# Norm sums of four blocks at once, on quarters of TensorE's columns

## What was changed

The norm sums of `diff` (512 tokens, once) and of the three hand-overs (two halves of 256 tokens each) are computed in another way. Four blocks of squares go at once to TensorE, each multiplied by a matrix of ones 32 columns wide, into rows 0 to 31, 32 to 63, 64 to 95 and 96 to 127 of one bank; a second group of four adds to the first. ScalarE copies the 128 rows to SBUF (`part_copy`), and one last product with a matrix of 1/128 (`last_stat`) joins the four sums; the scales of the roots go from 1/D to 4/D. The last product of the first half stands behind block 5 of the second half; that of the second half, and that of `diff`, stands ahead of block 3 of the unit that follows. In the hand-over ScalarE's copy of the first half comes after input 2 of the second half, and its root moves from after input 4 to after input 5.

```diff
@@ ScalarE
+            def part_copy(event, half):
+
+                act.wait_ge(part_done, PARTS[event, half] + 1)
+                tok = slice(0, T) if half is None else HALF[half]
+                nc.scalar.activation(psq[:, tok], OUT[:, :] if half is None else PART_HALF[half],
+                                     ACT.Copy).then_inc(part_ready, 1)
...
                 for half in range(2):
                     for k in range(KT):
                         half_input(following, k, half)
                         if half == 0 and k == 2:
                             half_root("post_" + name, D, 1)
-                        if half == 1 and k == 4:
-                            half_root(following, D, 0)
+                        if half == 1 and k == 2:
+                            part_copy(following, 0)
+                        if half == 1 and k == 5:
+                            half_root(following, D / 4, 0)
...
                 elif name in HALVED:
+                    part_copy(name, 1)
                     hi(c + 3)
-                    half_root(name, D, 1)
+                    half_root(name, D / 4, 1)
                 else:
                     root("final" if name == "diff" else name, D)
                     hi(c + 3)
                 if name == "diff":
+                    part_copy(name, None)
                     joint_root()
@@ TensorE
-            def gemm(c, x_hi, x_lo, ready, count, j=0):
+            def gemm(c, x_hi, x_lo, ready, count, j=0, midway=None):
...
                 for k in range(nk):
+                    if midway is not None and k == 3:
+                        last_stat(midway, None if midway == "diff" else 1)
                     pe.wait_ge(ready, count + k + 1)
...
                             half_block(c, k, tok, half and k == KT - 1)
+                        if half and k == lag + 3:
+                            last_stat(name, 0)
                         if k >= lag:
-                            half_stat(name, half, [SQUARES[name][:, k - lag, tok]], k - lag, KT)
+                            if (k - lag) % 4 == 3:
+                                part_stat(name, half, (k - lag) // 4)
                             if half == 0 and k == lag:
                                 pe.wait_ge(lo_ready, c + 2)
                             half_block(c + 1, k - lag, tok, half and k == KT + lag - 1)
...
+            def part_stat(event, half, group):
+
+                tok = slice(0, T) if half is None else HALF[half]
+                to = OUT[:, :] if half is None else PART_HALF[half]
+                if half != 1 and group == 0:
+                    stat_free(event)
+                for j in range(4):
+                    k = 4 * group + j
+                    if half == 0:
+                        pe.wait_ge(sq_first, HALF_SQ[event] + k + 1)
+                    else:
+                        pe.wait_ge(sq_ready, SQ_FIRST[event] + k + 1)
+                    mm = nc.tensor.matmul(to[32 * j:32 * (j + 1), :], ones[:, 0:32], SQUARES[event][:, k, tok],
+                                          start=(group == 0), stop=(group == 1))
+                if group == 1:
+                    mm.then_inc(part_done, 1)
+
+            def last_stat(event, half):
+
+                tok = slice(0, T) if half is None else HALF[half]
+                pe.wait_ge(part_ready, PARTS[event, half] + 1)
+                nc.tensor.matmul(STATB[:, :] if half is None else STAT_HALF[half], mean_p[:, :], psq[:, tok],
+                                 start=True, stop=True).then_inc(sum_first if half == 0 else sum_ready, 1)
...
                         gemm(c + 1, H_HI, H_LO, h_ready, count)
-                        stat_of_squares(name, [SQUARES[name][:, k, :] for k in range(KT)])
+                        for group in range(2):
+                            part_stat(name, None, group)
```

More of the change, by code:

```diff
@@ L169, in program @@
             X_FIRST[n] = KT * len(X_FIRST)
+    PARTS, parts_n = {}, 0
+    for n in ["diff"] + HALVED:
+        for half in ((None,) if n == "diff" else (0, 1)):
+            PARTS[n, half] = parts_n
+            parts_n += 1
     T_FIRST = {n: KT * i for i, n in enumerate(n for n in stages if n in CHAINED)}
@@ L344, in program @@
         EARLY_HALF = [bank[3], bank[4]]
+        PART_HALF = [STATB[:, HALF[1]], OUT[:, HALF[0]]]
         DOTS = [bank[3], bank[4], bank[5], bank[6]]
@@ L364, in program @@
         sq_ready, mean_ready = sem("sq_ready"), sem("mean_ready")
+        part_done, part_ready = sem("part_done"), sem("part_ready")
         tok_step, tok_spread = sem("tok_step"), sem("tok_spread")
@@ L1309, in joint_scale @@
                 dve.wait_ge(sum_ready, STAT["diff"] + 1)
-                chain(nc.vector.scalar_tensor_tensor(mean_sq[:, :], STATB[:, :], 1.0 / D, rstd2[:, :], ALU.mult, ALU.mult))
+                chain(nc.vector.scalar_tensor_tensor(mean_sq[:, :], STATB[:, :], 4.0 / D, rstd2[:, :], ALU.mult, ALU.mult))
                 nc.vector.tensor_tensor(mean_sq[:, :], mean_sq[:, :], rstd2[:, :], ALU.mult).then_inc(mean_ready, 1)
@@ L2326, in _ @@
                             first_units(name, c, h0)
-                            gemm(c + 2, H_HI, H_LO, h_ready, h0)
+                            gemm(c + 2, H_HI, H_LO, h_ready, h0, midway=name if name in HALVED else None)
                             gemm(c + 3, H_HI, H_LO, h_ready, h0)
@@ L2396, in _ @@
                         else:
-                            gemm(c + i, H_HI, H_LO, h_ready, h0)
+                            gemm(c + i, H_HI, H_LO, h_ready, h0, midway=name if i == 2 else None)
                         if i == KT:
@@ L2404, in _ @@
                     first_units(name, c, h0)
-                    gemm(c + 2, H_HI, H_LO, h_ready, h0)
+                    gemm(c + 2, H_HI, H_LO, h_ready, h0, midway=name)
                     gemm(c + 3, H_HI, H_LO, h_ready, h0)
```

## The computation

```python
def rms_norm(x, gain, eps=RMS_EPS):
    xf = x.astype(jnp.float32)
    y = xf * lax.rsqrt(jnp.mean(xf * xf, axis=-1, keepdims=True) + eps)
    return (y * gain.astype(jnp.float32)).astype(x.dtype)

def second_block(...):
    h = x
    for l in range(DEPTH):
        if l < N_A_LAYERS:
            a = diff_attention(rms_norm(h, a_norm_pre[l]), ...)
            h = h + rms_norm(a, a_norm_post[l])
        else:
            if l == N_A_LAYERS:
                k_sh, v_sh, c_sh = shared_kv(h, kv_norm, w_kvf, b_f)
            j = l - N_A_LAYERS
            a = forgetting_attention(rms_norm(h, b_norm_pre[j]), ...)
            h = h + rms_norm(a, b_norm_post[j])
        f = conv_ffn(rms_norm(h, ffn_norm_pre[l]), ...)
        h = h + rms_norm(f, ffn_norm_post[l])
    return h
```

## Where the time went without the edit

| | before |
|---|---|
| runs, us | 3217.30, 3217.35, 3218.54 |
| median, us | 3217.35 |
| span of the profiled execution, us | 3216.7 |
| TensorE busy | 3158.3 us (98%) |
| VectorE busy | 1744.4 us (54%) |
| ScalarE busy | 1160.1 us (36%) |
| GpSimd busy | 534.5 us (17%) |
| chain that ended last | TensorE 86%, VectorE 7%, issue 3%, ScalarE 3% |
| granted TensorE clock, mean | 0.993 of full speed |

### Its profile

The page is one execution under the profiler, slowest core; times in us unless marked ns, Lnnn a source line. Parts: engine busy times, 40 slices in busy tenths (PEclk is TensorE's granted clock), DMA queues, the critical chain, the costliest instruction groups (busy, mean ns, idle before and its releaser), DMA issues.

```text
span 3216.7 us, 42242 instructions
## 1 busy us (share of the span) xinstructions
PE 3158.3 (98%) x14778; PEld 2537.6 (79%) x14778; DVE 1744.4 (54%) x2707; ACT 1160.1 (36%) x1880; POOL 534.5 (17%) x482
## 2 busy tenths in 40 slices
PE   8999999999999999999999999999999999999998
PEld 6888876788888888776888878668888886778887
DVE  4434477543445434585543453557656546586474
ACT  4323246322223222354322232644324335443242
POOL 0000336200020000265100030231000422310004
PEclk9999999999999999999999999999999999999999
DMA  4355331333333333321333323112333231223332
GB/s 122 97 143 148 95 108 36 89 97 93 98 98 93 104 91 106 80 60 47 94 104 90 108 76 118 47 55 77 107 88 102 66 103 40 60 72 104 92 96 81
DMA packets 528363, 288.01 MB, mean 90 GB/s; under 512 B 13603, under 2 KB 520198, under 8 KB 528256
## 3 DMA queue, kind: packets, MB, share of 16 engines
q1 hardware_dynamic: 523648, 273.32, 29.4%
q0 software_dynamic: 4608, 13.30, 1.4%
HBM read 284.30 MB, written 10.02 MB: 91 GB/s over the span
## 4 chain that ended last, share of the span: by engine, by line
PE 86%; DVE 7%; issue 3%; ACT 3%; POOL 1%; DMA 0%; DVEq 0%; ACTq 0%; POOLq 0%
PE bank L1905 66%; PE bank L1918 5%; PE bank L2075 3%; PE bank L2185 2%; PE bank L1935 2%; PE bank L2227 2%; PE bank L2250 1%; PE bank L2011 1%; PE bank L1964 1%; DVE w_lo L1293 1%; ACT w_hi L817 1%; PE bank L1983 1%; DVE scaled_g L1399 0%; DVE tap_g L1488 0%; DVE norm_t L1383 0%
## 5 line engine op out<-in xcount | busy, mean ns | idle before, releaser
L817 ACT ACTIVATE w_hi<-w_raw 128x1024 fp32r<-128x1024 f32 (+2 forms) x477 | 534.0, 1119 | 1419.3 <-PE bank L1905 718.8
L1905 PE MATMUL bank<-h_hi,w_hi 128*128 128x512 f32 x2420 | 949.2, 392 | 7.4 <-DVE h_lo L1323 3.7
L1905 PE MATMUL bank<-h_hi,w_lo 128*128 128x512 f32 x2420 | 942.4, 389 | 0.0
L1905 PE MATMUL bank<-h_lo,w_hi 128*128 128x512 f32 x2408 | 937.7, 389 | 0.0
L1293 DVE TENSOR_TENSOR w_lo<-w_raw,w_hi 128x1024 fp32r<-128x1024 f32 (+1 forms) x445 | 616.0, 1385 | 526.1 <-ACT w_hi L817 526.1
L1905 PEld LDWEIGHTS bank<-h_hi,w_hi 128*128 128x128 f32 x2420 | 453.7, 187 | 115.1 <-issue 14.7
L1905 PEld LDWEIGHTS bank<-h_hi,w_lo 128*128 128x128 f32 x2420 | 453.8, 188 | 95.9
L1905 PEld LDWEIGHTS bank<-h_lo,w_hi 128*128 128x128 f32 x2408 | 451.7, 188 | 95.5 <-issue 1.9
L1905 PE MATMUL bank<-act_hi,w_hi 128*128 128x512 f32 x924 | 360.3, 390 | 0.0
L1905 PE MATMUL bank<-act_lo,w_hi 128*128 128x512 f32 x924 | 360.0, 390 | 0.0
L1905 PE MATMUL bank<-act_hi,w_lo 128*128 128x512 f32 x924 | 359.9, 390 | 0.0
(11 more groups left out here) (333 smaller groups left out, 4160.8 us busy)
## 6 DMA issues: line engine op xcount, KB each, us to landing
w_raw<-in_ffn_w_gate_dram SPq DMA_DIRECT2D x88, 512.0 KB, 3.8
w_raw<-in_ffn_w_up_dram SPq DMA_DIRECT2D x88, 512.0 KB, 3.8
w_raw<-in_ffn_w_down_dram SPq DMA_DIRECT2D x64, 704.0 KB, 4.6
w_raw<-in_ffn_w_in_dram SPq DMA_DIRECT2D x88, 512.0 KB, 3.8
w_raw<-in_ffn_w_out_dram SPq DMA_DIRECT2D x32, 704.0 KB, 4.7
w_raw<-in_w_in_dram SPq DMA_DIRECT2D x34, 512.0 KB, 3.8
w_raw<-in_a_w_qkv_dram SPq DMA_DIRECT2D x24, 512.0 KB, 3.8
w_raw<-in_w_out_dram SPq DMA_DIRECT2D x16, 512.0 KB, 3.8
```

The source lines that it names most:

```text
L817: nc.scalar.activation(split_home(c)[0][:, 0:nk, 0:cols], raw[c % 2][:, 0:nk, 0:cols], ACT.Copy).then_inc(hi_ready, 1)
L1905: mm = nc.tensor.matmul(result(c)[0:cols, :], w[:, k, 0:cols], x[k], start=(k == 0 and n == 0), stop=(k == nk - 1 and n == 2))
```

## A guess before measuring

TensorE, busy 98% of the span, was taken to bound the kernel. Differential attention's -4.4 us and +1.5 us for the second joined products behind three hand-overs summed to -2.9 us: 3214.5 us, range 3209 to 3219.

## On the chip

Run time stayed within half a per cent, up by 0.16%.

The changed kernel takes 3222.2 us (median of 20 runs, 3220.3 to 3224.1) against 3217.1 us (20 runs, 3215.8 to 3218.7) before: a ratio of 1.0016, 95% interval 1.001 to 1.0023, or about 5 us more. The forecast was 3214.5 us, range 3209 to 3219. The profiled execution has a span of 3220.9 us, where that of before had 3216.7 us.

What follows compares the result with a forecast made beforehand.

Steps and rivals of the forecast that it cites:

- Four quarters of TensorE's columns run at once, as on two halves: Norm products of differential attention: four column quarters start together as two halves do; two groups and one joined product cost 2.6 us.
- Differential attention gains 4.4 us: Differential attention: eight back-to-back norm products of 7.03 us become 3 x 0.88 = 2.6 us, saving about 4.4 us.
- The hand-overs end as before in spite of the loop, +0.0 us: Three hand-overs: the root waits for the joined product behind block 5, yet the end stays at about 2841.4, as before.
- the sum of `conv_1`: Hand-over to `conv_1`: input 6 starts at about 2839.1, not 2836.55; inputs, square, low part and block end at about 2841.4.
- Only the second joined product counts behind the hand-over, 0.44 us each: Unit following each hand-over: the second joined product adds about 0.44 us, taken as +0.5 us each, +1.5 in all.
- Without the loop the hand-overs would gain 1.3 us each: Three hand-overs: if the loop costs nothing, they gain about 1.3 us each, 3209.5 us; no separate chance given.
- A lower clock at the hand-overs costs 4 us each: Behind hand-overs: waiting TensorE gets the lower clock, a 4 us rise at each, about 3226 us; slower overall had 0.07.

## Afterwards

### Why the prediction was wrong

The main cause: at the three hand-overs the change made ScalarE's root of the first half's sum wait for a product that TensorE issues only behind block 5 of the second half, and the inputs 6 and 7 that stand behind that root on ScalarE waited with it. ScalarE stood still 2.5 to 2.9 us at each hand-over, and input 6 came 3.1 us later (12.0 instead of 8.9 us after the last input of the first half). With the old full-width products everywhere and that loop alone added, the kernel took 3223.6 us, 6.5 us more than the 3217.1 us before; with the whole change and the root taken after the last input it took 3218.4 us, 3.8 us less than the change's 3222.2 us. That is about half of what the change lost: by the traces it lost 5.1 us in the hand-overs and 2.8 us right behind them, and with the root moved the hand-overs lose 1.1 us. The other half is the second half's joined product behind each hand-over, forecast at 0.44 us each, and the lower clock.

- **Four quarters of TensorE's columns run at once, as on two halves: right.** Eight norm products of 512 tokens took 1.92 us instead of 7.03 us. The Trainium skill says the same on the page "TensorE: Matmul & The Clock Gate", section "Measured speedup vs the span model", where three column tiles of 32 gain 2.38 times; this trace has four, in float32, at 3.3 times (2.1 us instead of 6.9 us, counted to the second product behind them), and agrees.
- **Differential attention gains 4.4 us: right, slightly too much.** The joined product cost 0.86 us. With only this part of the change built, the way from the norm products to the next hand-over was 3.8 us shorter by the trace (3214.4 us against 3217.1 us, an interval that reaches from 6 us less to none).
- **The hand-overs end as before in spite of the loop, +0.0 us: wrong, and this is the step that failed.** The loop was named, and its size was nearly right for the conv stages: input 6 forecast 2.55 us late, measured 3.1 us (in `conv_1` low part 5 came 0.3 us later than reckoned, and block and product took 1.2 us instead of 0.8); the end of the hand-over forecast 0.1 us later, measured 0.65 and 0.76 us. For `fox` the sum of `conv_1` was used, and there the hand-over took 3.68 us more. GpSimd starts a cast of 3.60 us about 1 us after it has added the last residual block. Before, VectorE's last low part ended just ahead of it (2565.84, the cast at 2565.97); with the loop low part 6 came 1.4 us into the cast and took 2474 ns instead of 474. TensorE waited 2.42 us for it, and its next 15 products came 0.21 us apart instead of 0.12, at a granted 0.50: about 1.3 us of the 3.68 are that clock.
- **Only the second joined product counts behind the hand-over, 0.44 us each: too small in the conv stages.** The three units behind a hand-over took 0.48 us more in `fox`, but 1.16 and 1.17 us more in the conv stages. The product stood ahead of block 3 of a unit, so the norm's factor came that much later, ScalarE's and VectorE's work on the first outputs moved with it, and a weight's low part came 2.27 us after TensorE wanted it, 1.57 us before. With the joined product ahead of block 0 that wait was 1.50 us and the surplus 0.34 to 0.40 us.
- **Without the loop the hand-overs would gain 1.3 us each: wrong.** No row priced the 1.3 us, and by its own terms (3217.35 less 4.4 and three times 1.3) the time given for it is 3209.1 us, not 3209.5. With the root after the last input they took 14.75, 13.72 and 13.77 us, against 13.80, 13.66 and 13.69 us before. The eight products that went from each half had stood where TensorE would otherwise wait for VectorE's low parts: its waits for them rose from 7.9 to 12.7 us in that run. The joined product and a group of four now stand, with 1.1 us, ahead of the last inputs' blocks.
- **A lower clock at the hand-overs costs 4 us each: as the main cause, no.** The loop with the old products cost 6.5 us at a mean granted clock of 0.993, that of the kernel before. But the clock has a part. With the change the mean was 0.989 to 0.992, and 0.993 or 0.994 before; over the two conv hand-overs it was 0.84 and 0.86, and 0.95 and 0.99 before. With the root after the last input, TensorE, after waits for inputs, ran the last blocks of the hand-over to `conv_0` at a granted 0.50, where that hand-over was 0.95 us longer than before; and two of that kernel's ten runs, at 0.993 and 0.994, took 3 us less than the other eight, at 0.990. In `conv_1` the 5 us at the end of the 2.27 us wait for a weight's low part and behind it had 0.66 with the change; at the same place it was 1.00 before (a wait of 1.57 us) and with the joined product ahead of block 0 (1.50 us). How much of the changed kernel's loss the clock makes in all stays open.

The sum by the traces: about -3.8 us in differential attention, +5.1 us in the hand-overs (0.65, 3.68 and 0.76), +2.8 us behind them, which gives +4.1 us. The spans of the two profiled executions differ by 4.2 us, the medians by 5.1 us; the remaining 1 us lies within the spread of single runs (3 us).

### What to carry to other kernels

Cheaper products help only where TensorE sets the pace: here eight of them in a row gave 3.8 us, and the same eight between blocks that wait for other engines gave nothing. Before an operation is put into an in-order queue, list what the same queue still owes the others behind it: if its input depends on any of that, or on something that stands behind it elsewhere, there is a loop, and its time is the whole way round. Price each place where the change repeats by its own rows; the same late start that costs 0.7 us in one stage costs 3.7 us where another engine's long instruction lies in wait.

### What the runs showed of the hardware

- A VectorE instruction with two SBUF tensors that came 1.4 us into a GpSimd cast of 3.60 us (128 x 4096 elements) took 2474 ns instead of 474, and ended 0.3 us after the cast (2567.54 against 2567.26): it was held until the cast was over. With the old products and the loop alone it was the same: 2222 ns, to 0.3 us after the cast. A reciprocal with one tensor took its usual 1.75 us wholly inside the same cast, with the root after the last input. The Trainium skill, page "SBUF — State Buffer", section "SBUF: two separate sides", calls the port pair that the two engines share an exclusive lock for a whole instruction, which VectorE takes in a two-port mode, or with two SBUF inputs against a GpSimd operation that reads SBUF. The traces agree on the lock and on the two inputs; no run here shows the two-port mode.
- Four products on column quarters, of 256 float32 columns, cost about 0.76 us between float32r products (1.00 us from the last start ahead of them, 2835.13, to the second behind them, 2836.13, less two steps of 0.12 us). One full-width product of the same length, counted in the same way, costs 0.43 us (0.67 us from 2829.12 to 2829.79 before): four blocks for the price of 1.8. At 512 columns eight blocks in two groups cost 2.1 us, and 6.9 us before.
- In the 10.7 us around the first half's last inputs into `conv_1` (2821.2 to 2831.9 before, 2823.3 to 2834.0 after) the granted clock was 0.69 before and 0.52 with the change, with TensorE busy 9.09 and 7.93 us of them: where work was taken from an engine that waits anyway, the products that were left ran slower, in this pair of executions.
